# Splitting eight products of the first output projection and reordering the work around its first row tile

### Which function is being tuned?

```python
def token_mixing(h, mem, positions, mixer, p):
    ...
    mixed = jnp.concatenate([self_out, cross_out], axis=-1) @ p['w_out']
    return h + rms_norm(mixed, p['attn_post_g'])

def channel_mixing(h, layer_idx, p):
    xn = rms_norm(h, p['ffn_pre_g'])
    if layer_idx % 2 == 0:
        y = swiglu(xn, p['w_gate'], p['w_up'], p['w_down'])
    ...
    return h + rms_norm(y, p['ffn_post_g'])
```

### What does the change do?

Four edits. **(1)** Of (tile 1, half 0) and (tile 1, half 1), the products k = 0 to 3 become split products (`mix_split`). For that ACT and DVE make, at the step s = 8 of their attention loops, the high and low parts of `mixT[:, 0:4]` of tile 1 and of loads 10 and 12; the parts of the weights lie in slots 1 and 2 of `w_hi` and `w_lo`, so that pieces 1 and 2 of the SwiGLU can be cut only after the split products of half 0 and of half 1. **(2)** TensorE's order from the turn of unit 7 on: split products of half 0; the four memory products of tile 0; two head products of (tile 1, half 0); weighing of unit 7; split products of half 1; two memory products of (tile 1, half 0); one product of (tile 1, half 1); the turn of tile 0; the last three products. **(3)** For short units ACT copies both turned halves. **(4)** On ACT, unit 7's copy into `mixT` moves behind the first `post_norm`, and `cut_high0(2)` moves from behind the second `post_norm` to ahead of `raise_turned("f0T", 0)`. On DVE the subtraction for that piece stays where it was.

Left out below are the hunks that only rename the semaphores `mem_high` and `mem_low` to `early_high` and `early_low`.

```diff
@@ -435,6 +435,9 @@
 
         free_after = {}
         cut0_free = {}
+        out_free = {}
+        OUT_RAW = 2 + CUT0
+        MEM_PARTS = NT + 1
         cut_free = {}
         cut1_free = {}
 
...
@@ -455,6 +458,10 @@
 
             lo, hi = CUT0_COLS[i]
             return raw[:, (2 + i) % RAW, 0:hi - lo]
+
+        def out_parts(hf):
+
+            return w_hi[:, 1 + hf, :], w_lo[:, 1 + hf, :]
 
         def cut1_load(i):
 
...
@@ -716,7 +723,7 @@
                         begin(label, b + hf)
                     for k in ks:
                         ins = pe.matmul(bank(b + hf), mixT[:, k, tt * P:(tt + 1) * P], w[hf].at(k, 0, FB),
-                                        start=(k == 0), stop=(k == KD - 1))
+                                        start=(k == 0), stop=(k == KD - 1), skip_group_check=True)
                     if ks[-1] == KD - 1:
                         end(ins, label)
                         if tt == NT - 1:
...
@@ -726,6 +733,19 @@
 
                 for _ in range(n):
                     pe.matmul(bank(5, 0, P), ident[:, :], ident[:, :], start=True, stop=True, skip_group_check=True)
+
+            def mix_split(hf):
+
+                label = ("mix", 0, 1, hf)
+                begin(label, 2 + hf)
+                pe.wait_ge(early_low, MEM_PARTS + hf + 2)
+                w = [y.rearrange("p (c n) -> p c n", c=4) for y in out_parts(hf)]
+                for k in range(4):
+                    ins = thrice(bank(2 + hf), [y[:, k, P:2 * P] for y in (x_hi, x_lo)], [y[:, k, :] for y in w],
+                                 k == 0, False)
+                ins.then_inc(used, 1)
+                n_used[0] += 1
+                cut0_free[4 + hf] = (used, n_used[0])
 
             pe.wait_ge(ident_ok, 1)
             warm(2)
...
@@ -843,15 +863,18 @@
             turn_unit(UNITS0[-1])
             for i in range(NKV):
                 pe.wait_ge(*bk.empty(("o", UNITS0[NT * i + 1][0])))
-            mix_part(0, 1, {0: w[0]}, head_k, 2)
-            weigh_unit(UNITS0[-1])
+            out_free[0], out_free[1] = cut0_free[4], cut0_free[5]
+            mix_split(0)
             pe.wait_ge(*bk.empty(("o", UNITS0[-2][0])))
             mix_part(0, 0, w, memory_k, 0)
+            mix_part(0, 1, {0: w[0]}, head_k[4:], 2)
+            weigh_unit(UNITS0[-1])
+            mix_split(1)
             pe.wait_ge(*bk.empty(("o", UNITS0[-1][0])))
             mix_part(0, 1, {0: w[0]}, memory_k, 2)
-            mix_part(0, 1, {1: w[1]}, range(KD - 1), 2)
+            mix_part(0, 1, {1: w[1]}, range(4, 5), 2)
             turn(FPRE0, "f0T", (4, 5, 6, 7), [0])
-            mix_part(0, 1, {1: w[1]}, [KD - 1], 2)
+            mix_part(0, 1, {1: w[1]}, range(5, KD), 2)
             rot = [0]
 
             def gate_up(kind, b, tt, halves=range(2), cs=range(4)):
...
@@ -1388,8 +1411,9 @@
                     act.activation(esink[:, u, :], esink[:, u, :], ACT.Exp).then_inc(sink_ok, 1)
 
             def turned_probs(u, nk):
-                copy(("pT", u, 0), probsT(u)[:, 0, :, 0:nk, :],
-                     bank(4).rearrange("p (h k q) -> p h k q", h=2, k=2)[:, :, 0:nk, :])
+                for b in range(2 if nk == 1 else 1):
+                    copy(("pT", u, b), probsT(u)[:, b, :, 0:nk, :],
+                         bank(4 + b).rearrange("p (h k q) -> p h k q", h=2, k=2)[:, :, 0:nk, :])
 
             def mixed(u, i, tt):
                 copy(("o", u), mixT[:, 2 * i:2 * i + 2, tt * P:(tt + 1) * P],
...
@@ -1409,10 +1433,18 @@
                     if s == 0:
                         for tt in range(NT):
                             queries_in("b", tt)
+                    if s == len(units):
+                        act.wait_ge(*bk.full(("qcT", 0)))
+                        act.activation(x_hi[:, 0:4, P:2 * P], mixT[:, 0:4, P:2 * P], ACT.Copy).then_inc(early_high, 1)
+                        for hf in range(2):
+                            n = OUT_RAW + 2 * hf
+                            act.wait_ge(raw_full[n % RAW], 16 * (n // RAW + 1))
+                            act.wait_ge(*out_free[hf])
+                            act.activation(out_parts(hf)[0], raw[:, n % RAW, :], ACT.Copy).then_inc(early_high, 1)
                     if s == len(units) + 1:
                         cut_high0(0)
                         cut_high0(1)
-                    if s >= 2:
+                    if 2 <= s <= len(units):
                         mixed(*(units[s - 2][x] for x in (0, 2, 3)))
 
             def raise_part(label, out, src):
...
@@ -1516,10 +1548,11 @@
                 square_sum(norm, tt, (spare if norm == FPRE1 else xn)[:, tt, :], hres[:, tt, :])
 
             post_norm(POST0, 0, ("mix", 0), spare)
+            mixed(*(UNITS0[-1][x] for x in (0, 2, 3)))
             pre_norm(FPRE0, 0, 0)
+            cut_high0(2)
             raise_turned("f0T", 0)
             post_norm(POST0, 1, ("mix", 0), spare)
-            cut_high0(2)
             pre_norm(FPRE0, 1, 0)
             raise_turned("f0T", 1)
             for tt in range(NT):
...
@@ -1860,8 +1893,9 @@
                 ins.then_inc(norm_ok, 1)
 
             def turned_probs(u, nk):
-                copy(("pT", u, 1), probsT(u)[:, 1, :, 0:nk, :],
-                     bank(5).rearrange("p (h k q) -> p h k q", h=2, k=2)[:, :, 0:nk, :])
+                if nk > 1:
+                    copy(("pT", u, 1), probsT(u)[:, 1, :, 0:nk, :],
+                         bank(5).rearrange("p (h k q) -> p h k q", h=2, k=2)[:, :, 0:nk, :])
 
             def attend(units):
                 for s in range(len(units) + 2):
...
@@ -1875,6 +1909,15 @@
                     if 1 <= s <= len(units):
                         u, layer, i, keys = (units[s - 1][x] for x in (0, 1, 2, 6))
                         normalise(u, layer, i, (keys[1] - keys[0]) // P)
+                    if s == len(units):
+                        dve.wait_ge(early_high, MEM_PARTS + 1)
+                        dve.tensor_tensor(x_lo[:, 0:4, P:2 * P], mixT[:, 0:4, P:2 * P],
+                                          x_hi[:, 0:4, P:2 * P].bitcast(F32), ALU.subtract).then_inc(early_low, 1)
+                        for hf in range(2):
+                            dve.wait_ge(early_high, MEM_PARTS + hf + 2)
+                            high, low = out_parts(hf)
+                            dve.tensor_tensor(low, raw[:, (OUT_RAW + 2 * hf) % RAW, :], high.bitcast(F32),
+                                              ALU.subtract).then_inc(early_low, 1)
 
             n_part = [0]
 
```

More of the change, by code:

```diff
@@ L321, in trunk @@
         sink_in, sink_ok = sem("sink_in"), sem("sink_ok")
-        mem_high, mem_low = sem("mem_high"), sem("mem_low")
+        early_high, early_low = sem("early_high"), sem("early_low")
         soft_a, soft_b, soft_high = sem("soft_a"), sem("soft_b"), sem("soft_high")
@@ L573, in memory_part @@
                 if x == 0 and n == 0:
-                    pe.wait_ge(mem_high, NT + 1)
+                    pe.wait_ge(early_high, NT + 1)
                 elif n == 0:
-                    pe.wait_ge(mem_low, tt + 1)
+                    pe.wait_ge(early_low, tt + 1)
                 else:
-                    pe.wait_ge(mem_low, NT + 1)
+                    pe.wait_ge(early_low, NT + 1)
                 for c in range(4):
@@ L742, in _ @@
             memory_rows(w, 1, range(4))
-            free_after[1] = (mem_low, NT + 1)
+            free_after[1] = (early_low, NT + 1)
             for tt in range(NT):
@@ L1457, in _ @@
                 act.activation(mem_x[0][:, :, tt * P:(tt + 1) * P], memT[:, 4:8, tt * P:(tt + 1) * P], ACT.Copy)\
-                    .then_inc(mem_high, 1)
+                    .then_inc(early_high, 1)
             act.wait_ge(raw_full[1], 16)
-            act.activation(w_hi[:, MEM_SLOT, :], raw[:, 1, :], ACT.Copy).then_inc(mem_high, 1)
+            act.activation(w_hi[:, MEM_SLOT, :], raw[:, 1, :], ACT.Copy).then_inc(early_high, 1)
             def memory_out(tt):
@@ L1932, in _ @@
             for tt in range(NT):
-                dve.wait_ge(mem_high, tt + 1)
+                dve.wait_ge(early_high, tt + 1)
                 dve.tensor_tensor(mem_x[1][:, :, tt * P:(tt + 1) * P], memT[:, 4:8, tt * P:(tt + 1) * P],
-                                  mem_x[0][:, :, tt * P:(tt + 1) * P].bitcast(F32), ALU.subtract).then_inc(mem_low, 1)
-            dve.wait_ge(mem_high, NT + 1)
+                                  mem_x[0][:, :, tt * P:(tt + 1) * P].bitcast(F32), ALU.subtract).then_inc(early_low, 1)
+            dve.wait_ge(early_high, NT + 1)
             dve.tensor_tensor(w_lo[:, MEM_SLOT, :], raw[:, 1, :], w_hi[:, MEM_SLOT, :].bitcast(F32), ALU.subtract)\
-                .then_inc(mem_low, 1)
+                .then_inc(early_low, 1)
             scale_first(PRE0, hres)
```

### Where does the old version spend its time?

The page is one execution under the profiler, slowest core; times in us unless marked ns, Lnnn a source line. Parts: engine busy times, 40 slices in busy tenths (PEclk is TensorE's granted clock), DMA queues, the critical chain, the costliest instruction groups (busy, mean ns, idle before and its releaser), DMA issues.

```text
span 1358.1 us, 25921 instructions
## 1 busy us (share of the span) xinstructions
PE 1346.1 (99%) x11463; PEld 679.5 (50%) x11463; DVE 374.2 (28%) x424; ACT 295.7 (22%) x417; POOL 97.1 (7%) x233
## 2 busy tenths in 40 slices
PE   9999999999999999999999999999999999999997
PEld 7857888888889743333333333333333333333332
DVE  6846555555665521101101101101010110110111
ACT  6545333334577610010000000000001001001002
POOL 3002000000100161010010010001001001000001
PEclk9999999999999999999999999999999999999999
DMA  9709555555634399999999999999999999999993
GB/s 317 259 16 325 187 187 186 188 190 184 211 125 147 139 364 383 420 416 421 420 414 421 421 416 419 420 417 419 421 418 417 420 420 416 420 419 418 420 391 112
DMA packets 97432, 445.66 MB, mean 328 GB/s; under 512 B 10792, under 2 KB 21232, under 8 KB 64816
## 3 DMA queue, kind: packets, MB, share of 16 engines
q1 hardware_dynamic: 92192, 432.08, 80.7%
q0 software_dynamic: 3936, 11.98, 2.6%
q10 hardware_dynamic: 1200, 0.01, 0.1%
HBM read 437.06 MB, written 6.98 MB: 327 GB/s over the span
## 4 chain that ended last, share of the span: by engine, by line
PE 96%; DVE 2%; ACT 1%; issue 0%; DMA 0%; POOL 0%; DVEq 0%; POOLq 0%; ACTq 0%
PE psum L1262 43%; PE psum L1277 14%; PE psum L597 8%; PE psum L599 8%; PE psum L598 8%; PE psum L1281 7%; PE psum L718 2%; PE psum L761 1%; PE psum L564 1%; PE psum L528 0%; PE psum L884 0%; DVE reg_a L1859 0%; PE psum L580 0%; DVE nmax L1840 0%; PE psum L673 0%; PE psum L684 0%
## 5 line engine op out<-in xcount | busy, mean ns | idle before, releaser
L1262 PE MATMUL psum<-ring,reg_a 128*32 128x384 f32 (+1 forms) x6144 | 578.8, 539 | 0.0
L1262 PEld LDWEIGHTS psum<-ring,reg_a 128*32 128x32 f32 x6144 | 200.0, 110 | 376.6 <-issue 376.5
L2248 DVE TENSOR_TENSOR work<-memb,psum 128x1152 f32<-128x1152 f32 (+1 forms) x16 | 39.9, 2496 | 516.9 <-PE psum L1262 516.9
L1277 PE MATMUL psum<-ring,reg_b 128*32 128x512 f32 x1024 | 121.6, 592 | 0.0
L1890 DVE TENSOR_TENSOR w_lo<-raw,w_hi 128x2048 fp32r<-128x2048 f32 x42 | 96.1, 2291 | 81.6 <-ACT w_hi L1428 81.5
L597 PE MATMUL psum<-w_hi,x_hi 128*128 128x512 f32 (+2 forms) x304 | 117.0, 385 | 0.4 <-DVE x_lo L1885 0.2
L599 PE MATMUL psum<-w_hi,x_lo 128*128 128x512 f32 (+2 forms) x304 | 115.3, 379 | 0.0
L598 PE MATMUL psum<-w_lo,x_hi 128*128 128x512 f32 (+2 forms) x304 | 115.1, 379 | 0.0
L1725 ACT ACTIVATE memb<-psum 128x1152 f32<-128x1152 f32 (+1 forms) x16 | 20.6, 1290 | 385.1 <-PE psum L1262 385.1
L1428 ACT ACTIVATE w_hi<-raw 128x2048 fp32r<-128x2048 f32 x42 | 80.4, 1917 | 94.1 <-PE psum L599 94.1
L1277 PE MATMUL psum<-ring,reg_a 128*32 128x512 f32 x768 | 91.2, 592 | 0.0
(11 more groups left out here) (335 smaller groups left out, 1174.8 us busy)
## 6 DMA issues: line engine op xcount, KB each, us to landing
ring<-in_l_w_down SPq DMA_DIRECT2D x112, 1024.0 KB, 22.6
ring<-in_l_w_gate SPq DMA_DIRECT2D x64, 1024.0 KB, 22.8
ring<-in_l_w_up SPq DMA_DIRECT2D x64, 1024.0 KB, 22.6
ring<-in_l_w_gate SPq DMA_DIRECT2D x64, 768.0 KB, 21.2
ring<-in_l_w_up SPq DMA_DIRECT2D x64, 768.0 KB, 21.7
raw<-in_l_w_gate SPq DMA_DIRECT2D x14, 1024.0 KB, 5.3
raw<-in_l_w_up SPq DMA_DIRECT2D x14, 1024.0 KB, 5.2
raw<-in_l_w_down SPq DMA_DIRECT2D x14, 1024.0 KB, 5.5
```

Of the source, the lines that this page charges most:

```text
L1262: ins = pe.matmul(psum[G * c:G * c + G, b0 + g, 0:w], picked[:, g, k, :], x[:, w * c:w * c + w], start=(k == 0), stop=(k == KD - 1), skip_ ...
L1277: pe.matmul(psum[G * q:G * q + G, 6, :], h[:, g, 2 * i + c, :], x[:, c, hf * 512:(hf + 1) * 512], start=(first and c == 0), stop=(final an ...
L2248: dve.tensor_tensor(x.rearrange("p (g c r) -> p g c r", g=NGRP, r=G), act_e[:, 0:NGRP * w].rearrange("p (g r c) -> p g c r", g=NGRP, r=G), ...
```

### How fast was the old version?

| | us |
|---|---|
| median of 3 runs (1359.5 to 1360.41) | 1359.71 |
| the profiled execution's own time | 1359.98 |
| its span, first to last instruction | 1358.1 |
| TensorE busy | 1346.1 (99%) |
| VectorE busy | 374.2 (28%) |
| ScalarE busy | 295.7 (22%) |
| granted TensorE clock, mean | 0.999 |

### What did the forecast say?

TensorE, holding 96% of the chain of waits, was taken to bound the kernel. A SwiGLU start 2.3 us later, all savings counted, less 0.3 given back made +2.0: 1361.7 median (1362.0 profiled), own range 1361.3 to 1363.9.

### Did it help?

The edit hardly moved the run time (+0.24%).

| | before | changed |
|---|---|---|
| median of 12 runs, us | 1359.61 (1358.97 to 1360.41) | 1362.99 (1362.07 to 1364.29) |
| ratio, 95% interval | | 1.0024 (1.0016 to 1.0032) |
| the profiled execution's own time, us | 1359.98 | 1364.29 |
| its span, us | 1358.1 | 1362.3 |
| granted TensorE clock, mean | 0.999 | 0.997 |

The change costs 3.4 us, 0.24%. In the changed kernel's listing the lines are shifted: a plain product is L725, a split one L604 to L606, the turn of a unit's probabilities L691, the turn of the normalised rows L535, the raising copies L1453, `post_norm`'s and `pre_norm`'s squares L1387, `cut_high` L1460, `cut_rest` L1933; some experiments lie one or two lines further on.

A forecast was written before the change was run, and what follows sets the result against it.

The forecast's parts named there:

- the late load: ACT's cut_high0(2) waits for load 16 ahead of the raising copies; SwiGLU at 112.0 against 109.71, loss 2.3 us.
- The split: Eight split products before the SwiGLU save 1.26 us of TensorE's time; making their parts on ACT and DVE costs nothing.
- The copies of short units: In the attention loop, moving three copies from DVE to ACT gains 0.5 us, between 0 and 0.9.
- Given back at row tile 1: Tile 1's square follows the raising copies sooner, giving back 0.31 us through tile 1's turn, bounds 0 to 0.31.
- The net: Whole kernel: +2.3 for the late SwiGLU less 0.3 given back, +2.0 us.
- The likeliest case: The forecast: late load at full clock, +2.0 us, 1361.7 median, within 0.2%; chance 0.63.
- rival A: TensorE's clock falls in the new gap before the SwiGLU; +4.4 us, 1364.1; chance 0.25.
- the argument against A: TensorE's new gap of 4.5 us is shorter than the 5.2 without matmuls before the clock fell at the kernel's end.
- B: Load 16, freed before 96, is there when ACT comes; all 2.1 to 2.4 us earlier, 1357.5; chance 0.06.
- C: ACT's added copies lengthen the attention loop; the 0.5 gain becomes a loss up to 0.4, 1362.6 us; chance 0.06.

The follow-up runs named there:

- the early free: Changed kernel, all orders kept, with load 16 waiting only for the split products of half 0; 1358.42 us, ratio 0.9990.
- the move alone: Kernel before with only ACT's cut_high0(2) moved ahead of raise_turned of tile 0; 1359.78 us, ratio 1.0001.
- the line moved back: Changed kernel with ACT's cut_high0(2) again behind the second post_norm; 1358.10 us, ratio 0.9990.
- the gap filled: Changed kernel with 17 small identity products into unused bank 7 after the last product of (tile 1, half 1); 1361.99 us, ratio 1.0017.
- the last version: Changed kernel with load 16 freed early and DVE's low part of piece 2 moved ahead of the second post_norm; 1357.43 us, ratio 0.9984.

### Why was the prediction right or wrong, point by point?

**What bounds, and the late load: right.** The step that was said to decide did. Load 16 was foreseen issued at 103.4, landed at 108.5, the SwiGLU at 112.0 with 4.5 idle; the rows show 103.67, 108.8, 112.11 and 4.16. That it is the landing and not the copy is shown by the early free. That it is the meeting of two edits is shown by the move alone, which is nearly harmless, and by the line moved back, with which the rest gains 1.5.

**The split: right.** 1.26 foreseen, 1.3 measured by taking it out. Its parts were free: DVE's busy time in that stretch rose by 5.0 and ACT's by 4.1, and TensorE's 22 records still took 9.44.

**The copies of short units: right in kind, too large.** 0.5 was the term; the trace shows 0.33. The chain of waits in the loop, which was DVE's from 60 on before, is TensorE's up to 69 in the changed kernel, and ACT is busy for 14.52 of 15.36; which of the two takes the difference was not tried.

**Given back at row tile 1: right.** With the gap filled, the SwiGLU starts 2.4 later than before and the turn of tile 1 2.0 later (119.55 against 117.54): 0.4 against 0.31.

**The net: +2.0 foreseen for the forecast, +2.5 (+1.1 to +3.5) measured with the clock kept up.** The interval holds the forecast.

**The likeliest case: wrong.** What came is rival A, by its median slower by over 0.2% (0.24%, interval 0.16 to 0.32), and not the forecast with a full clock. That 1363.0 also lies inside the forecast's own range, 1361.3 to 1363.9, is no support for it: the granted clock tells the two apart, not the time. The step that failed is the argument against A: "4.5 is less than 5.2", from one fall at the kernel's end. One fall gives one distance, not a threshold; four more gave 2.1 to 5.0, and at 5.0 the fall came after the SwiGLU had begun. Here the rule that was quoted beside A, of the Trainium skill (TensorE: Matmul & The Clock Gate, "HAM oscillation — how this bites in real kernels"), was the better guide than the single row: three of the four profiles agree with it as it stands, and in the fourth the burst began at the full clock and was slowed 0.85 later. A's price was too large too, 2.4 from the kernel's start: 1.0 to 2.0 came. Of the low stretch 5.5, 4.8, 5.1 and 3.4 lay under the SwiGLU's matmuls in the four profiles; at 0.43 a matmul instead of 0.23 that is 2.5, 2.2, 2.4 and 1.6 lost. At the turn of row tile 1 about 0.6 less is left of each, 0.30 of it because with the gap filled that turn waits for DVE's scaled rows and in the changed kernel for nothing; the rest was not followed up. So the time is 1363.0, between the forecast's 1361.7 and A's 1364.1.

**Rivals B and C: did not come.** B's condition was made true by two of the experiments. Its SwiGLU start came about; but its price, 2.1 to 2.4, was not reached: 1.2 to 1.5. B's sum passed the whole gain at the SwiGLU's start on to the end. With the line back that start is 2.14 earlier than before, counted from unit 5's turn (33.23 against 35.37), and the turn of row tile 1 only 1.35 (41.85 against 43.20), which is what the split alone is worth there: TensorE waits 0.67 for the low part of piece 2 and then for row tile 1's normalised rows. It takes the last version, in which that chain is shorter too, to get 2.1.

### What carries over to other kernels?

When a copy that waits for a transfer is moved ahead of other work on its engine, follow the transfer back to what frees its buffer, and put that time beside the new order, not the old one. Two edits that are each harmless can meet there: one moves the use ahead, the other moves the release back. And a new gap on TensorE like the 4.2 us here should be priced twice, once as the wait and once as a fallen clock behind it; one earlier fall of the clock is no bound for the next.

### What did the runs show of the hardware that was not expected?

The granted clock fell 2.8, 2.1, 2.3 and 5.0 us after TensorE's last product in four executions of the same program, and stayed at half for 6.8, 6.8, 6.8 and 3.4 us: on top of its wait, the same gap costs 1.0 to 2.0 us from run to run.

POOL's scaling of one number a partition lasts 0.97 when it starts beside DVE's subtraction of 2048 columns, and 0.18 when that is out of the way. With the load freed early it ends at 113.49 + 0.97 = 114.46, where DVE's subtraction, from 112.12 for 2.29, ends at 114.41. That POOL waits there for DVE is what these rows suggest and what moving the subtraction bears out. Not every DVE instruction holds it: in the changed kernel the same scaling lasts 0.19 at 112.79, beside DVE's product of a PSUM result with the gains (112.74 for 1.23), and the subtraction reads both its inputs from SBUF. Whether that is the reason was not tried.
